# Attention of the mixers in steps of two heads, the chunk inversion in 64x64 blocks, and the merge on four PSUM banks with GpSimd's additions

**Trace summary.** How to read it: one execution, slowest core, us unless ns; L and a number is a source line. 1 busy time by engine, 2 the same in 40 slices (tenths; PEclk the granted TensorE clock), 3 DMA queues, 4 the chain that set the end, 5 groups by cost and what they waited for, 6 DMA issues and landing times.

```text
span 2540.8 us, 38174 instructions
## 1 busy us (share of the span) xinstructions
PE 2439.1 (96%) x15300; PEld 2141.6 (84%) x15300; DVE 1682.5 (66%) x2467; ACT 1280.2 (50%) x1939; POOL 22.4 (1%) x31
## 2 busy tenths in 40 slices
PE   7999989999999899999999999989999999999999
PEld 7987878889978788888888888888878888887887
DVE  5758677657667677766766676677657745565774
ACT  4435646545345544544444444455656545455553
POOL 1000000000000000000000000000000000000000
PEclk9999999999999999999999999999999999999999
DMA  7423257656233366676676676553435654343564
GB/s 232 129 61 122 92 163 197 188 164 173 72 98 100 132 180 191 179 196 191 177 198 191 183 199 189 183 175 116 143 117 164 190 188 144 117 166 116 164 184 149
DMA packets 477837, 401.11 MB, mean 158 GB/s; under 512 B 21056, under 2 KB 443200, under 8 KB 477552
## 3 DMA queue, kind: packets, MB, share of 16 engines
q1 hardware_dynamic: 475392, 391.42, 51.3%
q0 software_dynamic: 2288, 7.48, 0.9%
HBM read 397.80 MB, written 1.05 MB: 157 GB/s over the span
## 4 chain that ended last, share of the span: by engine, by line
PE 81%; DVE 11%; ACT 5%; issue 2%; DMA 0%; SPq 0%; DVEq 0%; ACTq 0%
PE bank L1238 21%; PE bank L896 21%; PE bank L1241 11%; PE bank L732 4%; PE bank L1041 3%; DVE WL L2101 3%; PE bank L735 2%; ACT WH L1537 2%; PE bank L842 2%; PE bank L1045 2%; PE bank L966 1%; PE bank L935 1%; PE bank L824 1%; PE bank L794 1%; PE bank L801 1%
## 5 line engine op out<-in xcount | busy, mean ns | idle before, releaser
L2101 DVE TENSOR_TENSOR WL<-RAW,WH 128x2048 fp32r<-128x2048 f32 (+2 forms) x375 | 845.1, 2255 | 501.2 <-ACT WH L1537 499.2
L1537 ACT ACTIVATE WH<-RAW 128x2048 fp32r<-128x2048 f32 (+2 forms) x375 | 707.4, 1886 | 305.7 <-PE bank L896 260.3
L1238 PE MATMUL bank<-XTB,WH 128*128 128x512 f32 x2336 | 585.0, 392 | 0.0
L1238 PEld LDWEIGHTS bank<-XTB,WH 128*128 128x128 f32 x2336 | 420.5, 189 | 75.6
L1241 PEld LDWEIGHTS bank<-XTB,WL 128*128 128x128 f32 x2336 | 318.7, 190 | 22.8
L1241 PE MATMUL bank<-XTB,WL 128*128 128x256 f32 x2336 | 325.7, 282 | 0.0
L1810 ACT ACTIVATE WK<-bank 128x256 f32<-128x256 f32 x308 | 101.3, 381 | 393.9 <-PE bank L1241 374.3
L2555 DVE TENSOR_TENSOR WK<-bank,WK 128x256 f32<-128x256 f32 x308 | 116.2, 419 | 63.7 <-ACT WK L1810 63.5
L896 PE MATMUL bank<-WL,HIDH 128*128 128x512 f32 x616 | 156.9, 392 | 0.0
L896 PE MATMUL bank<-WH,HIDH 128*128 128x512 f32 x616 | 155.6, 390 | 0.0
L896 PE MATMUL bank<-WH,HIDL 128*128 128x512 f32 x616 | 155.2, 389 | 0.0
(11 more groups left out here) (432 smaller groups left out, 3114.2 us busy)
## 6 DMA issues: line engine op xcount, KB each, us to landing
RAW<-in_exp_w SPq DMA_DIRECT2D x256, 512.0 KB, 4.4
RAW<-in_w_in SPq DMA_DIRECT2D x106, 512.0 KB, 4.6
RAW<-in_ffn_w_gu SPq DMA_DIRECT2D x88, 512.0 KB, 4.8
RAW<-in_ffn_w SPq DMA_DIRECT2D x66, 512.0 KB, 4.4
RAW<-in_ffn_w_down SPq DMA_DIRECT2D x44, 512.0 KB, 4.3
RAW<-in_xa_w_kv SPq DMA_DIRECT2D x32, 512.0 KB, 4.3
RAW<-in_od_w_in SPq DMA_DIRECT2D x24, 512.0 KB, 4.5
RAW<-in_ev_w_in SPq DMA_DIRECT2D x20, 512.0 KB, 4.6
```

The costliest lines, as they stand in the source:

```text
L1238: mm(dst[:, :], wh[:, k, e * P:(e + 1) * P], XTB[:, :, k, :], start=(k == 0), stop=False)
L1537: av(whi(u), raw(u), ACT.Copy).then_inc(sem("wh_ready"), 1)
L2101: v.tensor_tensor(wlo(u), raw(u), whi(u).bitcast(fp32), ALU.subtract).then_inc(sem("wl_ready"), 1)
```

**Starting point.**

- median of 3 runs: 2546.87 us (2540.01 to 2547.31)
- the profiled execution: 2542.54 us, its span 2540.8 us
- PE busy, PEld, DVE, ACT, POOL: 96%, 84%, 66%, 50%, 1%
- mean granted TensorE clock: 0.991
- mixer 0: scan to merge: inversion 106 to 147 us, attention 177 to 306, merge 306 to 343
- mixer 1: the same 543 us later
- MoBA attention: 1732 to 1792 us

**Reference program.**

```python
p_swa, p_rwkv, p_fox, p_dsa, p_gate = split_cols(x @ w_in, IN_GROUPS)
o_swa  = swa_branch(...)     # 8 heads of 64, keys in a window of chunks, with sinks
o_rwkv = rwkv7_branch(...)   # 4 heads: state = state*w + sa (kk*a) + v k, token by token
o_fox  = fox_branch(...)     # 4 heads, causal, logits + c[q] - c[k]
o_dsa  = dsa_branch(...)     # 4 heads, each query attends to its 64 best-scored tokens
gates = sigmoid(p_gate + gate_bias)             # (tokens, 4 branches, 1024)
for i, (o, w) in enumerate(branches): merged += gates[:, :, i] * (o @ w)
return merged @ w_out
```

**Patch.**

**Attention.** A unit is now a pair of heads (2p, 2p+1) with a token tile: 16 steps for a mixer, 8 for MoBA. The scores of the two heads come from rows 0 to 63 and rows 64 to 127 of the array and go to two banks (2 and 3 or 4 and 5); the two contexts go to partitions 0 to 63 and 64 to 127 of bank 7; the turned probabilities of both heads share bank 6. DVE and ACT handle two heads with one instruction each, except the exponentials; the normalisation becomes a tensor times a broadcast tensor. A PE step is scores(i), filler, context(i-2), turn(i-1). The filler table has 17 slots of 3 to 5 pieces; DVE's side work is regrouped (group norm in step 2, two rounds of `select` in each of steps 3 to 10). `scores`, `turn` and `context` stay for cross attention alone.

**Inversion.** The gram matrices are kept as their diagonal blocks: [128, 64] instead of [128, 128], the blocks of the first chunk on partitions 0 to 63 and of the second on 64 to 127. A 128x128 product becomes two 64x64 products in opposite corners of the array, both to the same bank.

**Merge.** Banks 0, 1, 6, 7 instead of 0 and 1; job j waits for job j-4; DVE only multiplies, and GpSimd adds. ACT's splits of weight units and its sigmoids of raw gates change order there.

```diff
@@ tables
-MIX_FILL += [(f"a{_i}", 2 + (_i % 4 == 0)) for _i in range(32)]
+MIX_FILL += [(f"a{_i}", 4 + (_i % 3 == 0 or _i == 1)) for _i in range(15)] + [("a15", 3), ("a16", 3)]
-EV_FILL = [2 - (i % 8 == 7) for i in range(16)] + [2, 2, 2]
+EV_FILL = [4] * 8 + [3, 1]
+MERGE_BANKS = (0, 1, 6, 7)
@@ GpSimd
+                for k in range(12):
+                    fp = (k % 2 + 2 * (k // 4)) if k < 8 else k - 8
+                    pool.wait_ge(sem("merge_taken"), 16 * L + k + 5)
+                    if k > 1:
+                        pool.wait_ge(sem("merge_added"), 8 * L + min(k - 1, 8))
+                    acc = MRG[:, 2 * fp:2 * fp + 2, :]
+                    nc.gpsimd.tensor_tensor(acc, MTMP[:, k % 4, :, :], acc, ALU.add)\
+                        .then_inc(sem("merged" if k >= 8 else "merge_added"), 1)
@@ TensorE, attention
+            def pair_scores(n, unit):
+                kind, p, t = unit
+                nk, qk, _, _ = pair_at(kind, p, t)
+                if n >= 2:
+                    pe.wait_ge(sem("scores_taken"), n - 1)
+                b = score_bank(n)
+                for o, (lhsT, rhs) in enumerate(qk):
+                    last = mm(bank[b + o][:, 0:nk * P], lhsT, rhs, start=True, stop=(kind != "fox"), skip_group_check=kind == "fox")
...
+            def pair_turn(n, unit):
+                nk = unit[2] + 1
+                pe.wait_ge(sem("probs_ready"), n + 1)
+                if n >= 1:
+                    pe.wait_ge(sem("pt_ready"), n)
+                for o in range(2):
+                    for kt in range(nk):
+                        last = nc.tensor.transpose(bank[PT_BANK][:, (2 * o + kt) * P:(2 * o + kt + 1) * P],
+                                                   soft(n)[:, o, kt * P:(kt + 1) * P], ident)
+                last.then_inc(sem("pt_psum"), 1)
...
+                for kt in range(nk):
+                    for o in range(2):
+                        last = mm(bank[CTX_BANK][o * HD:(o + 1) * HD, 0:P], vs[kt][o], PT[:, o, kt * P:(kt + 1) * P],
+                                  start=(kt == 0), stop=(kt == nk - 1), skip_group_check=True)
+                last.then_inc(sem("ctx_psum"), 1)
...
+                for i in range(len(units) + 2):
+                    if i < len(units):
+                        pair_scores(n0 + i, units[i])
+                    filler(i)
+                    if i >= 2:
+                        pair_context(n0 + i - 2, units[i - 2])
+                    if 1 <= i < len(units) + 1:
+                        pair_turn(n0 + i - 1, units[i - 1])
@@ TensorE, grams and inversion
-                        last = mm(half(GRAM_BANKS[4 * w + h])[:, t, :], BKT[hb:hb + HD, w, h // 2, t * P:(t + 1) * P],
-                                  ARF[hb:hb + HD, h // 2, t, :], start=True, stop=True)
+                        for t in range(NT):
+                            for turn in range(2):
+                                for o in range(2):
+                                    h, b = 2 * p + o, CH * ((o + turn) % 2)
...
+                                    last = mm(half(GRAM_BANKS[4 * w + h])[b:b + CH, t, 0:P].rearrange("p (w n) -> p w n", w=2),
+                                              BKT[hb:hb + HD, w, p, tok], AR[hb:hb + HD, p, t, :, b:b + CH],
+                                              start=True, stop=True)
...
-                            last = mm(bank[2 + g][:, (i % 4) * P:(i % 4 + 1) * P], LM[:, i, :],
-                                      ident if lv == 0 else XI[:, i, :], start=True, stop=True)
+                            for tb in BLOCKS:
+                                last = mm(bank[2 + g][tb, (i % 4) * CH:(i % 4 + 1) * CH], LM[tb, i, :],
+                                          ident_chunk[tb, :] if lv == 0 else XI[tb, i, :], start=True, stop=True)
@@ TensorE, merge
-                                if j >= 2:
-                                    pe.wait_ge(sem("merge_taken"), j - 1)
+                                if j >= 4:
+                                    pe.wait_ge(sem("merge_taken"), j - 3)
@@ ScalarE
+            def pair_exps(n, unit):
+                kind, p, t = unit
+                w = (t + 1) * P
+                act.wait_ge(sem("nmax_ready"), n + 1)
+                for o in range(2):
...
+                    last = av(soft(n)[:, o, 0:w], soft(n)[:, o, 0:w], ACT.Exp, bias=bias, accum_out=stat(n, 1)[:, one])
...
+                    filler(i)
+                    if i >= 2:
+                        pair_ctx_out(n0 + i - 2, units[i - 2])
+                    if 1 <= i < len(units) + 1:
+                        pair_pt_out(n0 + i - 1, units[i - 1])
+                    behind(i)
...
+                ahead(u)
+                opened(1)
+                ahead(u + 1)
+                opened(2)
+                ahead(u + 2)
+                opened(3)
@@ VectorE
+                signal(stt(soft(n)[:, :, 0:w], PS[:, b:b + 2, 0:w], SCORE_SCALE[kind], mask, ALU.mult, ALU.add), "scores_taken")
...
+                red = v.tensor_reduce(nm, soft(n)[:, :, 0:w], axis=AX, op=ALU.max, negate=True)
...
+                signal(v.tensor_tensor(soft(n)[:, :, 0:w], soft(n)[:, :, 0:w], ri.unsqueeze(2).to_broadcast([P, 2, w]), ALU.mult),
+                       "probs_ready")
...
+                    if 3 <= i < 11:
+                        select(2 * i - 6)
+                        select(2 * i - 5)
...
-                                    signal(v.tensor_tensor(tmp[:, j % 2, :, :], g, half(j % 2), ALU.mult), "merge_taken")
-                                    ins = v.tensor_tensor(acc, tmp[:, j % 2, :, :], acc, ALU.add)
+                                    if j >= 8:
+                                        dve.wait_ge(sem("merge_added"), 8 * L + j - 7)
+                                    v.tensor_tensor(MTMP[:, j % 4, :, :], g, half(MERGE_BANKS[j % 4]), ALU.mult)\
+                                        .then_inc(sem("merge_taken"), 1)
```

More of the change, by code:

```diff
@@ new lines, in attention, with scores @@
+            def attention(stage, filler):
+                n0, units = UNITS[stage]
+                for i in range(len(units) + 2):
[6 more added lines that the diff above has]
+                        pair_turn(n0 + i - 1, units[i - 1])
+            def scores(n, unit):
+                qk, _ = cross_unit(*unit)
+                if n >= 2:
+                    pe.wait_ge(sem("scores_taken"), n - 1)
+                for i, (lhsT, rhs) in enumerate(qk):
+                    last = mm(bank[6 + n % 2][:, 0:S], lhsT, rhs, start=(i == 0), stop=(i == 1))
@@ L945, in scores @@
                 last.then_inc(sem("scores_ready"), 1)
             def turn(n, unit):
-                kind, h, t = unit
-                nk = unit_at(kind, h, t)[0]
                 pe.wait_ge(sem("probs_ready"), n + 1)
-                if n >= 2:
-                    pe.wait_ge(sem("pt_ready"), n if kind in CROSS else n - 1)
-                for kt in range(nk):
-                    last = nc.tensor.transpose(half(pt_bank(kind, n))[:, 0, kt * P:(kt + 1) * P],
-                                               SMX[:, n % 4, kt * P:(kt + 1) * P], ident)
+                pe.wait_ge(sem("pt_ready"), n)
@@ L956, in turn @@
+                for kt in range(NT):
+                    last = nc.tensor.transpose(half(0)[:, 0, kt * P:(kt + 1) * P], SMX[:, n % 4, kt * P:(kt + 1) * P], ident)
                 last.then_inc(sem("pt_psum"), 1)
             def context(n, unit):
-                kind, h, t = unit
-                nk, _, vs, (parts, outs) = unit_at(kind, h, t)
+                _, vs = cross_unit(*unit)
                 pe.wait_ge(sem("pt_ready"), n + 1)
-                if n >= 2:
-                    pe.wait_ge(sem("ctx_taken"), n if kind in CROSS else n - 1)
@@ L964, in context @@
-                for e in range(outs.stop - outs.start):
-                    for kt in range(nk):
-                        last = mm(bank[ctx_bank(kind, n)][parts, e * P:(e + 1) * P], vs[kt][e], PT[:, n % 2, kt * P:(kt + 1) * P],
-                                  start=(kt == 0), stop=(kt == nk - 1))
-                last.then_inc(sem("ctx_psum"), 1)
-            def attention(stage, filler=None):
-                n0, units = UNITS[stage]
-                for i in range(len(units) + 3):
-                    if i < len(units):
-                        scores(n0 + i, units[i])
-                    if filler is not None:
-                        filler(i)
-                    if 2 <= i < len(units) + 2:
-                        turn(n0 + i - 2, units[i - 2])
-                    if i >= 3:
-                        context(n0 + i - 3, units[i - 3])
+                pe.wait_ge(sem("ctx_taken"), n)
```

350 lines of the change are left out of this document (180 added, 170 removed).

**Outcome.** The edit saved 2.8% of the run time.

The changed kernel takes 2471.98 us (median of 4 runs, 2470.74 to 2477.97) against 2543.94 us: a ratio of 0.972, 95% interval 0.970 to 0.975. The profiled execution took 2470.74 us with a span of 2469.0, so 71.8 us less than the profiled one of before; the forecast was 72, and 2473 us for a typical run. On the page (part 1, busy time by engine) PE is busy for the same share as in the earlier trace rows, with 69 us less to do; GpSimd has 39 us more.

What follows compares the result with a forecast made beforehand. PE, busy for 96% of the span, was taken as the bound. Savings of 42 + 2 + 17 + 3 + 8 = 72 us from 2542.5 gave 2470.5, 2473 for a typical run; range 2457 to 2503.

Steps and rivals of the forecast that it cites:

- part 5: Merge: four banks and additions on GpSimd save 8 us for two mixers; the wait for the first sum's low part stays.
- Part 1: Attention on PE: two heads' scores and contexts at one head's price, transposes not overlapping; 2.1 us a pair, 42 us saved.
- Part 2: Waits of the mixers' attention: net 1 us saved in each mixer, 2 us; bounds -3 to +4 in each.
- the root's wait: PE's attention wait for the group norm's root, 2.0 us before; about 1 us was to be left.
- turn 2: PE's transposes of pair 2's probabilities in attention; PE was to wait 1.5 to 2.5 us there, behind the group norm.
- The tail's wait: PE's wait for attention's last turned probabilities, 1.8 us before; it was to shrink to about 0.9 us.
- Part 3: Inversion: 480 overlapping 64x64 products take 18.0 us instead of 27.8, with 1.3 us for waits; 8.5 us saved in each mixer.
- Rival A: Inversion: the blocks, writing to one bank, don't overlap; 17 us lost, 2492 us; chance 0.13.
- Part 4: Grams: columns for the array halve; 1.5 us saved in each mixer (0.5 to 2.7), 3 in all.
- rival B: Merge: GpSimd's additions are slow, DVE waits at the buffer, PE behind it; 2485 us, or 2513 at 3.5 us; chance 0.13.
- C: Attention: the softmax chain becomes the bound, PE waits for probabilities at the turn; 80 us, 2551; chance 0.03.
- D: Attention: two heads' scores and contexts run one after the other; 37 us of the saving gone, 2510; chance 0.04.

**Why the prediction was right, point by point.**

**The total** was 71.8 us against 72, closer than its terms: the inversion gave 3.3 us more than forecast and the MoBA attention 2.4 more, the merge with its output product 3.9 less, the attention of the mixers 0.9 less, and 1.1 us went ahead of the grams. That the sum hit within 0.2 us is luck; the mechanisms below, part 5's last wait apart, are not.

**Part 1** (two heads at the price of one) holds: 3.35 us against 3.29, by the scores and by the contexts. The transposes do not overlap, as said. For MoBA the sum left out a term: before, PE lacked 2.3 us in that window, after it 0.6; these waits, 1.7 us, went as well. The other 0.6 us are open.

**Part 2** named the place: the root's wait is gone, where about 1 us was forecast to stay, and turn 2 waits 1.76 us, within 1.5 to 2.5. That turns 3 and 4 wait too (0.6 and 0.8) was within its bounds, not in its words. The tail's wait is 0.7, against 0.9 forecast. The clock's loss stayed: the attention's mean grant is 0.98 again.

**Part 3** held in its mechanism and was short by 1.6 us. By the forecast's own count, with the filler at 13.4 us, the 480 instructions cost 31.1 - 13.4 = 17.7 us against 18.0; the rest is that the 1.3 us of waits did not come. The two terms are split differently, though: the stretches of 64x64 products last 15.6 us, 0.0325 an instruction, and the filler between them 15.5, because it carries the changes of shape. The forecast's 0.0375 is high for another reason as well: in the 24 instructions of the earlier trace rows the last five are no pairs, 0.38 us until the filler.

```profile
152.00 0.45 PE L1110 MATMUL bank<-WK,G 64*64 64x64 f32 x5
```

Rival A did not happen: both corners write to one bank, and their instructions start 7 ns apart. The rule that stood beside it, from the Trainium skill, "PSUM — Partial Sum Buffer", section "PSUM bank collisions raise a hardware error", does not show in any time here, nor in the result, which is the reference's; the measurement decides. The forecast had also read the rule as one that costs time. The section says that the hardware doesn't make a colliding access wait but reports an error, and the pair of row tiles that it gives as measured wrote to one bank and one quadrant of partitions; the two blocks here lie in different ones.

**Part 4** was right: 1.5 us in each mixer.

**Part 5** is the step that failed by half. Its price for an addition, 1.3 us, was right where DVE isn't reading two operands in SBUF (1.86 times DVE's 0.69), and the gap-free product too (28.97 us, 240 x 0.12 = 28.8). Inside the merge the change gave even more than the 4.0 us forecast: 5.7 us in mixer 0 and 6.9 in mixer 1. What was wrong is "the wait for the first sum's low part stays". It went from 2.1 to 5.0 us, 2.9 us more in each: the last branch's first addition started 1.8 us after its operand was there, behind a backlog, and was held up by a split of DVE, 3.3 us in all. And in mixer 0 the longer wait was followed by sixteen matmuls at 0.41 us instead of 0.23, 2.8 us more than before, of which the output product as a whole kept 2.4; in mixer 1 they were slow before the change already (5.4 us, now 5.7), and it lost 0.3. Four additions in twelve cost 2.3 to 3.3 us; that is rival B's price in a third of them, but not its place: DVE never waited for the buffer, PE never for a bank. The output product after it paid.

**Rivals C and D** did not come. C's tie of DVE and PE in the steps with select cost nothing by itself: with the group norm out of step 2 no turn waits; behind the group norm turns 3 and 4 waited 0.6 and 0.8 us. (C's 2551 was counted from 2470.5, the other rivals from 2473.) D is excluded by the 7 ns and by the contexts issued head by head.

**What to carry to other kernels.**

In this kernel two operations on opposite halves or corners of the array cost about as much as one, and this could be read off an existing line of the same trace before anything is built. When an operation moves to GpSimd, its price alone does not settle it: list which DVE instructions read two SBUF operands at that time, and above all which addition stands last in front of PE; give that one back to DVE, and let no split stand between it and what PE waits for. A longer wait of PE can cost more than its length: here 2.9 us more of waiting came with up to 2.4 us more in the output product, at a lower clock.

**What the runs showed that was not expected.**

- GpSimd and DVE lengthen each other: an addition of 1.3 us is recorded at 2.3 or 3.3, DVE's split of 1.22 at 1.94, its addition of 0.69 at 1.07.
- PE does not need its instructions in turns for the halves to overlap: four of one half in a row cost nothing, eight of one corner in a row cost 5.06/480 = 0.011 us each.
- One change of the array's shape less in a step saved 0.084 us, seen alone by the order of turn and contexts in the MoBA attention.
- Behind the wait of 1.64 us the output product kept full clock in all four cases; behind 2.9 to 5 us it took 1 to 3 us longer in each; behind 2.1 to 2.3 us its first sixteen matmuls were 1.6 to 2.6 us slower in three cases of six, two of the six being the kernel before.
